# Expert weights in 32 KB rows: 4 MB transfers with one wait each

## The edit

The weights are laid out anew on the host. Four chunks of gate-up, or all eight of down, stand side by side in one 32 KB row for each of the 128 partitions. A load of the steady loop then fills four neighbouring slots: two transfers of 4 MB for gate-up and one for down, each with one wait of the queue for the slots and one wait of TensorE for the data. The first loads (experts 0 and 1) stay in 1 MB pieces, in the old order, but count on the semaphore of their group of four. The other weights of two chunks (`w_o_attn`, `w_o_pool`, `w_ple_gate`) get 8 KB rows, and `w_ple_gate` semaphores of its own.

```diff
+GU_ROW = 4
+DN_ROW = 4
 def two_chunks(w, u):
-    return w[2 * u * P:(2 * u + 2) * P, :].rearrange("(j p) n -> p j n", p=P)
+    return w[u].rearrange("p (j n) -> p j n", j=2)
...
+def load_gu_row(e, h, kk, landed):
+    src = w_gate_up[e, kk] if isinstance(e, int) else \
+        w_gate_up[bass.ds(e, 1), kk].rearrange("o p n -> (o p) n")
+    dst = ring[:, 8 * h + GU_ROW * kk:8 * h + GU_ROW * (kk + 1), :].rearrange("p s n -> p (s n)")
+    sp.dma_start(dst, src).then_inc(landed, 16)
+def load_down_row(e, uu, first, landed):
+    src = w_down[e, uu] if isinstance(e, int) else w_down[bass.ds(e, 1), uu].rearrange("o p n -> (o p) n")
+    dst = ring[:, first + DN_ROW * uu:first + DN_ROW * (uu + 1), :].rearrange("p s n -> p (s n)")
+    sp.dma_start(dst, src).then_inc(landed, 16)
...
-def next_gu(e, h, chunks=range(KD)):
-    for k in chunks:
-        sp.wait_ge(gu_used, (e - 2) * KD + k + 1)
-        load_gu(e, h, k, s_gu[h][k])
+def next_gu(e, h, rows=range(KD // GU_ROW)):
+    for kk in rows:
+        sp.wait_ge(gu_used, (e - 2) * KD + GU_ROW * (kk + 1))
+        load_gu_row(e, h, kk, s_gu[h][kk])
 def next_down(e):
-    for u in range(4):
-        sp.wait_ge(dn_used, (e - 1) * 4 + u + 1)
-        load_down(e, u, s_dn[u])
-GU_FIRST = 2
+    for uu in range(4 // DN_ROW):
+        sp.wait_ge(dn_used, (e - 1) * 4 + DN_ROW * (uu + 1))
+        load_down_row(e, uu, 16, s_dn[uu])
 def next_both(e, h):
-    next_gu(e, h, range(GU_FIRST))
+    next_gu(e, h, range(1))
     next_down(e - 2)
-    next_gu(e, h, range(GU_FIRST, KD))
+    next_gu(e, h, range(1, KD // GU_ROW))
...
 # TensorE, gate_up
 for k in range(KD):
-    pe.wait_ge(s_gu[h][k], landed)
+    if k % GU_ROW == 0:
+        pe.wait_ge(s_gu[h][k // GU_ROW], landed)
...
 # TensorE, down
 for u in range(4):
-    pe.wait_ge(arrivals[u], landed)
+    if u % DN_ROW == 0:
+        pe.wait_ge(arrivals[u // DN_ROW], landed)
```

More of the change, by code:

```diff
@@ L173, in block_kernel @@
         s_wout = [sem(f"wout_landed{i}") for i in range(2)]
-        s_gu = [[sem(f"gu_landed{h}_{k}") for k in range(KD)] for h in range(2)]
-        s_dn = [sem(f"down_landed{u}") for u in range(4)]
-        s_dn_last = [sem(f"late_down_landed{u}") for u in range(4)]
+        s_gu = [[sem(f"gu_landed{h}_{kk}") for kk in range(KD // GU_ROW)] for h in range(2)]
+        s_dn = [sem(f"down_landed{uu}") for uu in range(4 // DN_ROW)]
+        s_dn_last = [sem(f"late_down_landed{uu}") for uu in range(4 // DN_ROW)]
+        s_ple_gate = [sem(f"ple_gate_landed{u}") for u in range(4)]
         s_ple_proj, s_fg = sem("ple_proj_landed"), sem("final_g_landed")
@@ L259, in load_gu @@
             def load_gu(e, h, k, landed):
-                src = w_gate_up[e] if isinstance(e, int) else w_gate_up[bass.ds(e, 1)].rearrange("o d f -> (o d) f")
-                sp.dma_start(ring[:, 8 * h + k, :], src[k * P:(k + 1) * P, :]).then_inc(landed, 16)
-            def load_down(e, u, landed):
-                src = w_down[e] if isinstance(e, int) else w_down[bass.ds(e, 1)].rearrange("o d f -> (o d) f")
-                sp.dma_start(slot2(16 + u), two_chunks(src, u)).then_inc(landed, 16)
+                src = w_gate_up[e, k // GU_ROW, :, k % GU_ROW * NW:(k % GU_ROW + 1) * NW]
+                sp.dma_start(ring[:, 8 * h + k, :], src).then_inc(landed, 16)
+            def load_gu_row(e, h, kk, landed):
[3 more added lines that the diff above has]
+                sp.dma_start(dst, src).then_inc(landed, 16)
+            def load_down(e, u, landed):
+                sp.dma_start(ring[:, 16 + u, :], w_down[e, u // DN_ROW, :, u % DN_ROW * NW:(u % DN_ROW + 1) * NW]).then_inc(landed, 16)
+            def load_down_row(e, uu, first, landed):
+                src = w_down[e, uu] if isinstance(e, int) else w_down[bass.ds(e, 1), uu].rearrange("o p n -> (o p) n")
+                dst = ring[:, first + DN_ROW * uu:first + DN_ROW * (uu + 1), :].rearrange("p s n -> p (s n)")
+                sp.dma_start(dst, src).then_inc(landed, 16)
             half = BLOCK * KD // 2
@@ L302, in _ @@
             for k in (5, 6):
-                load_gu(1, 1, k, s_gu[1][k])
-            load_down(0, 3, s_dn[3])
+                load_gu(1, 1, k, s_gu[1][k // GU_ROW])
+            load_down(0, 3, s_dn[3 // DN_ROW])
             sp.wait_ge(po_done, 4)
-            load_gu(0, 0, 5, s_gu[0][5])
-            load_down(0, 1, s_dn[1])
+            load_gu(0, 0, 5, s_gu[0][5 // GU_ROW])
+            load_down(0, 1, s_dn[1 // DN_ROW])
             sp.wait_ge(ao_done, 4)
             for k in (0, 6):
-                load_gu(0, 0, k, s_gu[0][k])
+                load_gu(0, 0, k, s_gu[0][k // GU_ROW])
             for k in (1, 2):
-                load_gu(1, 1, k, s_gu[1][k])
+                load_gu(1, 1, k, s_gu[1][k // GU_ROW])
             sp.wait_ge(merged_full, 4)
-            load_gu(1, 1, 7, s_gu[1][7])
-            load_down(0, 0, s_dn[0])
+            load_gu(1, 1, 7, s_gu[1][7 // GU_ROW])
+            load_down(0, 0, s_dn[0 // DN_ROW])
             sp.wait_ge(wout_done, 2)
             for k in (1, 2):
-                load_gu(0, 0, k, s_gu[0][k])
+                load_gu(0, 0, k, s_gu[0][k // GU_ROW])
             for k in (3, 4):
-                load_gu(1, 1, k, s_gu[1][k])
+                load_gu(1, 1, k, s_gu[1][k // GU_ROW])
             sp.wait_ge(wout_done, 4)
             for k in (3, 4, 7):
-                load_gu(0, 0, k, s_gu[0][k])
+                load_gu(0, 0, k, s_gu[0][k // GU_ROW])
             load_gu(1, 1, 0, s_gu[1][0])
@@ L326, in _ @@
             sp.wait_ge(logits_mm, 2)
-            load_down(0, 2, s_dn[2])
+            load_down(0, 2, s_dn[2 // DN_ROW])
             for half in range(2):
                 sp.dma_start(bd_half[half], b_down[:, half * BANK:(half + 1) * BANK]).then_inc(s_bd, 16)
-            def next_gu(e, h, chunks=range(KD)):
-                for k in chunks:
-                    sp.wait_ge(gu_used, (e - 2) * KD + k + 1)
-                    load_gu(e, h, k, s_gu[h][k])
+            def next_gu(e, h, rows=range(KD // GU_ROW)):
+                for kk in rows:
+                    sp.wait_ge(gu_used, (e - 2) * KD + GU_ROW * (kk + 1))
+                    load_gu_row(e, h, kk, s_gu[h][kk])
             def next_down(e):
-                for u in range(4):
-                    sp.wait_ge(dn_used, (e - 1) * 4 + u + 1)
-                    load_down(e, u, s_dn[u])
-            GU_FIRST = 2
+                for uu in range(4 // DN_ROW):
+                    sp.wait_ge(dn_used, (e - 1) * 4 + DN_ROW * (uu + 1))
+                    load_down_row(e, uu, 16, s_dn[uu])
             def next_both(e, h):
-                next_gu(e, h, range(GU_FIRST))
+                next_gu(e, h, range(1))
                 next_down(e - 2)
-                next_gu(e, h, range(GU_FIRST, KD))
+                next_gu(e, h, range(1, KD // GU_ROW))
             next_gu(2, 0)
@@ L358, in _ @@
             sp.dma_start(wpp, w_ple_proj.rearrange("(j p) n -> p j n", p=P)).then_inc(s_ple_proj, 16)
-            for u in range(4):
-                sp.dma_start(slot2(u), two_chunks(w_down[E - 1], u)).then_inc(s_dn_last[u], 16)
+            for uu in range(4 // DN_ROW):
+                load_down_row(E - 1, uu, 0, s_dn_last[uu])
             for u in range(4):
                 sp.wait_ge(dn_used, (E - 2) * 4 + u + 1)
-                sp.dma_start(slot2(16 + u), two_chunks(w_ple_gate, u)).then_inc(s_dn[u], 16)
+                sp.dma_start(slot2(16 + u), two_chunks(w_ple_gate, u)).then_inc(s_ple_gate[u], 16)
             sp.dma_start(fg_bc, norm_final_g.partition_broadcast(P)).then_inc(s_fg, 16)
@@ L370, in _ @@
                     sp.wait_ge(gu_used, (i + E) * KD)
-                    for k in range(KD):
-                        load_gu(e, 1, k, s_gu[1][k])
+                    for kk in range(KD // GU_ROW):
+                        load_gu_row(e, 1, kk, s_gu[1][kk])
                     sp.wait_ge(dn_used, (i + E) * 4)
-                    for u in range(4):
-                        src = w_down[bass.ds(e, 1)].rearrange("o d f -> (o d) f")
-                        sp.dma_start(slot2(u), two_chunks(src, u)).then_inc(s_dn_last[u], 16)
+                    for uu in range(4 // DN_ROW):
+                        load_down_row(e, uu, 0, s_dn_last[uu])
             for b in range(TB):
@@ L896, in _ @@
             turn_gathered(0)
-            gate_up(0, 0, 16)
+            gate_up(0, 0, 16 * GU_ROW)
             gather(1, 1, 0)
@@ L913, in pe_step @@
                 turn_sel(e - 1, e)
-                down(e - 1, e, e * 16)
+                down(e - 1, e, e * 16 + 16 * (DN_ROW - 1))
                 turn_gathered(e + 1)
@@ L917, in pe_step @@
                 scatter(e - 1, e, e + 2)
-            pe_step(1, 1, 16)
+            pe_step(1, 1, 16 * GU_ROW)
             with pe.Fori(1, E // 2 - 1) as it:
                 for h in range(2):
-                    pe_step(2 * it + h, h, it * 16 + 16)
-            pe_step(E - 2, 0, 8 * E)
-            gate_up(E - 1, 1, 8 * E)
```

(19 more changed lines are left out.)

## What the kernel has to compute

```python
def run_block(args):                       # one expert's tokens
    tok, wt, e = args
    xb = hf[tok]
    gu = xb @ w_gate_up[e] + b_gate_up[e]      # 1024 x 2048: 8 MB
    glu_in = jnp.minimum(gu[:, 0::2], SWIGLU_LIMIT)
    lin = jnp.clip(gu[:, 1::2], -SWIGLU_LIMIT, SWIGLU_LIMIT)
    hid = (lin + 1) * (glu_in * jax.nn.sigmoid(SWIGLU_ALPHA * glu_in))
    y = hid @ w_down[e] + b_down[e]            # 1024 x 1024: 4 MB
    return y * wt[:, None]
```

## Baseline

| | |
|---|---|
| time, median of 3 runs | 1182.87 us (1182.15 to 1183.24) |
| the profiled execution | 1180.88 us, its span 1179.1 us |
| TensorE matmuls busy | 1073.9 us, 91% of the span |
| DMA over the span | 440.93 MB (of 10^6 bytes), mean 374 GB/s |
| down product waiting for `w_down`, 92 waits | 67.5 us |
| chain that ended last | TensorE 52%, DMA 24%, the sync engine's queue 17% |

### One profiled run, no edit

How to read it: one execution, slowest core, us unless ns; L and a number is a source line. 1 busy time by engine, 2 the same in 40 slices (tenths; PEclk the granted TensorE clock), 3 DMA queues, 4 the chain that set the end, 5 groups by cost and what they waited for, 6 DMA issues and landing times.

```text
span 1179.1 us, 14328 instructions
## 1 busy us (share of the span) xinstructions
PE 1073.9 (91%) x5354; PEld 473.4 (40%) x5354; DVE 356.4 (30%) x603; ACT 203.5 (17%) x312; POOL 48.0 (4%) x39
## 2 busy tenths in 40 slices
PE   7998898999999899989899999999999999999987
PEld 6998873333333333333333322333333333333333
DVE  5547546222332222222222222222222222222323
ACT  4335622111111111111001110111111111111124
POOL 1321610000000000000000000000000000000000
PEclk9999998999999999999999999999999999999999
DMA  8676488999999999999999999999999999999930
GB/s 319 226 267 233 179 329 346 362 418 417 417 417 418 418 418 418 417 417 418 418 417 417 417 418 418 418 418 418 418 418 417 417 418 418 418 417 417 408 142 36
DMA packets 81752, 440.93 MB, mean 374 GB/s; under 512 B 7296, under 2 KB 10240, under 8 KB 46400
## 3 DMA queue, kind: packets, MB, share of 16 engines
q1 hardware_dynamic: 81152, 438.87, 91.5%
q10 hardware_dynamic: 576, 1.72, 0.4%
HBM read 437.95 MB, written 2.62 MB: 374 GB/s over the span
## 4 chain that ended last, share of the span: by engine, by line
PE 52%; DMA 24%; SPq 17%; DVE 2%; issue 2%; ACT 1%; POOL 1%; DVEq 0%; ACTq 0%
PE ps L636 48%; DMA ring<-in_w_down 23%; SPq L265 10%; SPq L261 7%; PE ps L874 2%; PE ps L833 1%; POOL ring_split L416 1%; DVE mid_split L1088 1%; DMA ring<-in_w_in 0%; DVE ring L1035 0%; PE ps L732 0%; PE ps L765 0%; DVE mid L1085 0%; ACT ring_split L447 0%; PE ps L840 0%
## 5 line engine op out<-in xcount | busy, mean ns | idle before, releaser
L636 PE MATMUL ps<-ring,xg 128*64 128x512 f32 x2048 | 448.2, 595 | 0.9 <-DVE xg L1166 0.9
L636 PE MATMUL ps<-ring,mid 128*64 128x512 f32 (+1 forms) x1088 | 271.3, 603 | 68.8 <-DMA ring<-in_w_down 67.5
L636 PEld LDWEIGHTS ps<-ring,xg 128*64 128x64 f32 x2048 | 144.7, 137 | 300.0 <-issue 298.9
L1166 DVE TENSOR_TENSOR xg<-ps,consts 128x512 f32<-128x512 f32 x32 | 22.1, 691 | 673.5 <-PE ps L833 673.5
L636 PEld LDWEIGHTS ps<-ring,mid 128*64 128x64 f32 (+1 forms) x1088 | 77.2, 140 | 240.5 <-DMA ring<-in_w_down 134.3
L553 ACT ACTIVATE gu_sb<-ps 128x1024 f32<-128x1024 f32 x32 | 32.7, 1023 | 448.5 <-PE ps L636 448.5
L1196 DVE TENSOR_TENSOR acc<-acc,ps 128x1024 f32<-128x1024 f32 x66 | 77.3, 1212 | 12.1 <-PE ps L636 12.1
L636 PE MATMUL ps<-acc_split,ring_split 128*128 128x256 f32 x384 | 69.8, 283 | 0.0
L563 ACT ACTIVATE y_sb<-ps 128x512 f32<-128x512 f32 x32 | 19.1, 597 | 289.9 <-PE ps L636 289.9
L636 PE MATMUL ps<-y_sb,sel 64*128 64x512 f32 x256 | 63.6, 615 | 0.7 <-ACT y_sb L563 0.7
L636 PE MATMUL ps<-hfn,pick 128*64 128x512 f32 x256 | 62.2, 607 | 0.8 <-DVE pick L1153 0.8
(11 more groups left out here) (167 smaller groups left out, 633.5 us busy)
## 6 DMA issues: line engine op xcount, KB each, us to landing
ring<-in_w_gate_up SPq DMA_DIRECT2D x256, 1024.0 KB, 20.6
ring<-in_w_down SPq DMA_DIRECT2D x128, 1024.0 KB, 24.9
ring<-in_w_in SPq DMA_DIRECT2D x15, 1024.0 KB, 5.4
ring<-in_w_out SPq DMA_DIRECT2D x4, 1024.0 KB, 4.9
ring<-in_w_ple_gate SPq DMA_DIRECT2D x4, 1024.0 KB, 14.1
ring<-in_w_o_pool SPq DMA_DIRECT2D x2, 1024.0 KB, 7.3
ring<-in_w_o_attn SPq DMA_DIRECT2D x2, 1024.0 KB, 7.4
bias_rows<-ring ACTq DMA_DIRECT2D x1, 1536.0 KB, 6.3
```

Source lines behind the costliest of these rows:

```text
L636: return pe.matmul(o, l, r, start=start, stop=stop, **kw)
L1166: tt(xg[:, h, :, :].rearrange("p (a c) s -> p a c s", a=2), bank(6).rearrange("p (c a s) -> p a c s", c=4, a=2), consts[:, C_FFN:C_FFN + K ...
```

## Timing with the edit

Faster: a run takes 1.3% less time than it did.

The changed kernel took 1167.87 us (median of 4 runs, 1164.48 to 1169.28), the kernel before 1182.51 us beside it (1181.63 to 1183.24): a ratio of 0.9872, 95% interval 0.9847 to 0.9897. The profiled execution took 1164.48 us, its span is 1162.7 us, 16.4 us shorter than before.

The account below looks back on a forecast made before the run. The prediction took the DMA queue as the bound from about 240 to 1036 us, before and after the change. Sum: 1182.9 - 25 (longer rows) + 11 (coarser pieces) = 1169 us, 8 times in 10 between 1160 and 1187.

Parts of the forecast that it names:

- the gain in the DMA-bound stretch: From about 240 to 1036 us: longer rows make the 332 MB of transfers 25 us faster.
- The 11: Sum entered for what the coarser pieces give back, once each and not per expert: 11 us.
- the forecast's own two terms: Coarser pieces: about 5 us more queue idling at the start, 5 us at the last down product of the DMA-bound stretch.
- the cost of a row: In DMA transfers, a row costs about 9 ns beyond its bytes, read from 4 KB and 8 KB rows.
- estimate for 32 KB rows: DMA-bound stretch: 2.43 us per MB, 29.2 us an expert, against 30.12 us before.
- the second step: Experts in the DMA-bound stretch: 29.2 us stays above TensorE's 26.45 us without waits, so still DMA-bound.
- 5 us at the start: First slot refill: a 4 MB slot group comes free after four chunks instead of one; the queue idles about 5 us more.
- 5 at the end: Last down product of the DMA-bound stretch waits for all 4 MB, then needs 7.09 us instead of 1.94: 5 us.
- fewer semaphore waits save TensorE nothing: TensorE in this kernel: fewer semaphore waits save it nothing.

## Afterwards

### Why the prediction was right

The forecast was 1169 us, and the kernel took 1167.87 us. That it came within 1.1 us is in part luck: the gain in the DMA-bound stretch was 26.8 us instead of 25, and what was given back, 26.8 less the measured 14.6, was 12.2 us instead of 11; the two misses go opposite ways. The 11 itself is more than the forecast's own two terms, 5.2 at the start and 5.2 at the end.

**The main cause is the length of the rows.** The prediction read the cost of a row from two kinds of 1 MB transfers in the old kernel, one with 4 KB and one with 8 KB rows, and its estimate for 32 KB rows was 29.2 us an expert; 29.15 was measured. Three numbers bear it out: with 4 KB rows 1 MB of down took 2.56 us; with all rows at 8 KB an expert took 29.82 us, 2.485 a MB; with all rows at 32 KB 29.15 us, 2.429 a MB. Per MB and DMA engine these are 16, 8 and 2 rows, so a row costs 0.075 / 8 = 9.4 ns by the first pair and 0.056 / 6 = 9.3 ns by the second: within the 0.01 us to which the first pair can be read, one straight line. Where in the path from HBM to SBUF a row costs this is not shown. With the changed kernel's 4 MB transfers and single waits kept and the rows alone cut to 8 KB, the kernel took 1185.15 us, 0.36% more than before the change. The number of transfers is no cause: 8 KB rows gave 29.82 us an expert in 4 MB and 29.85 in 1 MB transfers.

By that line 1 MB without any cost for rows would take 2.429 - 2 x 0.0093 = 2.41 us, 435 GB/s (an estimate from the rows above). The Trainium skill, "DMA: Bandwidth & Descriptors", section "Where 436 GB/s comes from", puts the ceiling of the 16 ports into SBUF at 435.2 GB/s. The traces agree: 432 GB/s was reached with 32 KB rows. By the same estimate still longer rows could win at most 2 x 0.0093 us a MB, 6 us over the 332 MB.

**The size of the gain.** Over the 332 MB of the DMA-bound stretch, 25 us were forecast; 332 x (30.12 - 29.15) / 12 is 26.8 us. That all of it counts was the second step: TensorE alone needs 26.45 us for an expert, still less than the DMA engines' 29.15, so no new limit took over. The changed kernel still waits for `w_down` at 26 experts, 48.1 us in all.

**What the coarse pieces give back.** Forecast were 5 us at the start and 5 at the end, once each. The end came out so: the last product that waits for data needed 7.09 us behind its bytes instead of 1.94. That it was 7.09 is luck of the order, as products behind a long wait mostly took 8.5 to 8.8 us and the last one stood behind a short wait (0.93 us). At the start the first load into a used slot went out 5.9 us later (201.11 against 195.20): 5.15 us of it is the later release of the slots, as forecast (7.13 us instead of 1.98 behind the start of expert 0's gate-up product), and 0.76 the later start of that product. In the profiled execution the DMA engines then idled 1.8 us less than before, since the next gate-up product ran at the full clock (13.95 us instead of 15.65), which only one of the other four new traces shows too. Together the pieces were also measured by themselves: the same 8 KB rows took 1172.67 us in 1 MB and 1185.15 us in 4 MB transfers, 12.5 us. The share of the start in the time is not settled: with the first 16 loads put back to 1 MB pieces the ratio to the kernel before was 0.9853 instead of 0.9872, 2.2 us, with intervals that overlap, and in the trace the DMA-bound stretch ended 1.5 us sooner.

**What the prediction missed** is small: the part behind the DMA-bound stretch took 1.2 us longer (142.22 against 141.03 us). Eight transposes behind a wait of 2.86 us took 1.94 us instead of 1.09, the 16 matmuls behind them 8.93 instead of 8.56, and the granted clock was 0.72 from 1121 to 1133 us against 0.84 in the like stretch of before. It does not take coarse pieces for this: with 8 KB rows in 1 MB transfers that part took 142.7 us. The prediction also held that fewer semaphore waits save TensorE nothing. That is so, but it did not see that the one longer wait often lowers TensorE's clock; no price of that can be measured in the DMA-bound stretch, as the next but one section shows.

### What to carry to other kernels

Where the DMA engines are busy all the time, look at the length of the contiguous row and not only at the size of the transfer: 8 KB rows left 2.3% (29.82 against 29.15 us an expert), 4 KB rows another 3% on their bytes (2.56 against 2.485 us a MB), and the rows are set by the host's layout. In 128 partitions a 32 KB row makes a 4 MB transfer. Price the coarser waits that come with it by what happens once, at the first refill and behind the last transfer (12.5 us here): in this DMA-bound loop they cost nothing per round (29.82 us an expert in 4 MB transfers against 29.85 in 1 MB), as the DMA engines stayed always busy.

### What the runs showed of the hardware

One wait of 2.6 us in place of four of 0.6 to 1.1 took TensorE's clock down in most cases. Windows of the changed kernel: the down product behind a wait of 2.62 us (605.42 to 614 us, in three parts), then one behind 0.95 us:

```profile
605.42:607.20 1.78, 1.78 (x6) 0.67 (x8) 0.00 (x0) 0.00 (x0) 0.00 (x0) 0.57 1.11 479
607.20:609.00 1.80, 1.80 (x6) 0.48 (x5) 0.00 (x0) 0.00 (x0) 0.00 (x0) 0.50 0.93 400
609.00:614.00 5.00, 5.00 (x24) 1.44 (x20) 0.00 (x0) 0.00 (x0) 0.00 (x0) 0.99 0.99 426
634.58:641.60 7.02, 7.02 (x32) 2.21 (x33) 0.00 (x0) 0.00 (x0) 0.00 (x0) 1.00 1.03 443
```

(Over stretches this short the last two columns are rough: a DMA share above 1 stands there.) The granted clock falls to 0.5, the lower of its two levels (1.2 of 2.4 GHz), for about 3.5 us, and the product takes 8.78 us instead of 7.09. Then the next wait is shorter by that (0.95 us), and the clock stays at full speed through it: long and short waits alternate, 605.42, 634.58, 663.72, while the data arrive evenly. Of the 14 waits of 2.6 us in this trace, 11 were followed by a product of 8.48 to 8.78 us and three by one of 7.09, among them this one:

```profile
838.55 7.09 PE L653 MATMUL ps<-ring,mid 128*64 128x512 f32 x32 [2.62 <-DMA ring<-in_w_down]
```

Behind the 12 shorter waits, 0.23 to 1.23 us, it was always 7.09. With four short waits instead (down alone in 1 MB transfers) the clock was 1.00 from 300 to 900 us and the kernel took 1166.55 us, no measurable difference: under a DMA-bound loop a lower clock comes out of the next wait.

Where the DMA engines are not always busy, a lower clock does cost time, and it varies: the gate-up product of expert 1, at the start, took 13.95 us in two of the six traces and 15.65 to 16.71 us in four. Executions of one kernel differ by 2.7 to 5.4 us, and the longer ones mostly have the lower mean clock: with down alone in 1 MB transfers 1163.97 and 1164.85 us at 0.991, 1168.25 and 1169.05 us at 0.987. With one trace for each kernel, that the clock is the cause is not shown.
